# A four-layer transformer kernel: turning the attention probabilities two steps behind their scores instead of three

## What was changed

Two numbers change. `lag` is 2 for the differential attention too, so that round n turns step n - 2 and multiplies the values that end with step n - 3. The third group of clock-keeping matmuls, in round 2 where turning now starts, goes from 7 to 0. Nothing else is edited; what follows from `lag` (which step a round's turning waits for, the number of rounds, when a slot of exponentials may be written again) is computed from it.

```diff
-                self.lag = 3 if self.diff else 2
+                self.lag = 2
...
-                        keep_clock(((13, 0, 0) if A.mla else (9, 7, 7) if A.diff else (8, 8, 0))[n], STAT if A.mla else AUX)
+                        keep_clock(((13, 0, 0) if A.mla else (9, 7, 0) if A.diff else (8, 8, 0))[n], STAT if A.mla else AUX)
```

## What the kernel has to compute

```python
def diff_attn(q, k, v, lam):
    s = jnp.einsum("bqhmd,bkhmd->bhmqk", q.astype(F32), k.astype(F32)) * (B_QK_DIM ** -0.5)
    p = jax.nn.softmax(s, axis=-1)
    a = p[:, :, 0] - lam * p[:, :, 1]
    return jnp.einsum("bhqk,bkhd->bqhd", a, v.astype(F32))
...
        k_all = jnp.concatenate([k, k_c], axis=1)
        v_all = jnp.concatenate([v, v_c], axis=1)
        o = blocked_diff_attn(q, k_all, v_all, lam)
```

## The kernel as it stood

| | |
|---|---|
| time, median of 3 runs | 3563.87 us (3563.13 to 3563.88) |
| the profiled execution's own time | 3563.23 us |
| its span in the profile | 3561.4 us |
| mean granted TensorE clock | 0.992 of full speed |
| busy share of the span | PE 95%, DVE 57%, ACT 37%, POOL 12% |
| attention of layer 0 | about 290 to 385 us |
| attention of layer 1 | about 1234 to 1311 us |
| 1240 to 1270 us (30 us) | PE busy 22.41, DVE 23.05, ACT 19.43, POOL 21.56; clock 1.00 |
| 305 to 345 us (40 us) | PE busy 33.45, DVE 30.55, ACT 26.94, POOL 25.82; clock 0.96 |
| 385 to 395 us (10 us) | PE busy 8.56; clock 0.83 |

### Profiler output for the unedited kernel

One profiled execution on the slowest core, in us unless ns is written; L12 is line 12 of the kernel. 1 busy time (PEld: TensorE's weight loads), 2 busy tenths in 40 slices (PEclk: granted clock), 3 DMA queues, 4 the chain that ended last, 5 costly groups with the idle time before them and its releaser, 6 DMA issues.

```text
span 3561.4 us, 47397 instructions
## 1 busy us (share of the span) xinstructions
PE 3385.8 (95%) x18907; PEld 2755.0 (77%) x18907; DVE 2033.4 (57%) x3206; ACT 1310.7 (37%) x1974; POOL 426.7 (12%) x387
## 2 busy tenths in 40 slices
PE   7998999999999889999999889999999999999998
PEld 5776788888877667887887567888888866578886
DVE  3766456535557655868534756663555555564355
ACT  4346332212224454323233544321222545444233
POOL 2004450000000040000002541000000023200000
PEclk9999999999999999999999999999999999999999
DMA  5440133333322103546321112342432211123332
GB/s 188 139 136 13 43 59 120 131 99 126 125 62 72 48 2 107 189 160 202 105 58 42 25 37 61 110 138 90 130 128 68 57 36 32 32 77 99 96 100 73
DMA packets 477242, 321.87 MB, mean 90 GB/s; under 512 B 54872, under 2 KB 450558, under 8 KB 477024
## 3 DMA queue, kind: packets, MB, share of 16 engines
q1 hardware_dynamic: 467104, 304.13, 28.0%
q0 software_dynamic: 9920, 14.71, 1.6%
HBM read 313.20 MB, written 3.57 MB: 89 GB/s over the span
## 4 chain that ended last, share of the span: by engine, by line
PE 83%; DVE 8%; ACT 4%; issue 3%; DMA 1%; POOL 0%; SPq 0%; DVEq 0%; ACTq 0%; POOLq 0%
PE PS L1077 79%; PE PS L1389 3%; DVE CPROD L2707 2%; DVE TMP L2470 1%; DVE HL L2454 1%; DVE TMP L3008 1%; ACT BIG L1906 1%; DVE ATT L2541 1%; DMA RAW<-in_w_in 1%; ACT TMP L1832 1%; ACT SPH L1697 0%; DMA XSTG<-in_x 0%; ACT HH L1835 0%; ACT PTR L1884 0%; DVE CACC L2786 0%
## 5 line engine op out<-in xcount | busy, mean ns | idle before, releaser
L1077 PE MATMUL PS<-HH,SPH 128*128 128x512 f32 (+1 forms) x3424 | 1171.6, 355 | 32.5 <-ACT HH L1835 11.9
L1077 PE MATMUL PS<-HL,SPH 128*128 128x512 f32 (+1 forms) x3424 | 1132.8, 354 | 7.7 <-DVE HL L2454 7.4
L1077 PEld LDWEIGHTS PS<-HH,SPH 128*128 128x128 f32 x3424 | 650.0, 190 | 146.5 <-issue 34.2
L1077 PE MATMUL PS<-HH,SPL 128*128 128x512 f32 (+1 forms) x3424 | 737.0, 355 | 0.0
L1077 PEld LDWEIGHTS PS<-HL,SPH 128*128 128x128 f32 x3424 | 641.7, 190 | 101.6 <-DVE HL L2454 15.5
L2302 DVE TENSOR_TENSOR SPL<-RAW,SPH 128x1024 fp32r<-128x1024 f32 (+3 forms) x367 | 458.2, 1249 | 370.1 <-ACT SPH L1697 369.9
L1077 PEld LDWEIGHTS PS<-HH,SPL 128*128 128x128 f32 x3424 | 578.0, 190 | 97.8 <-issue 7.2
L1697 ACT ACTIVATE SPH<-RAW 128x1024 fp32r<-128x1024 f32 (+3 forms) x367 | 393.2, 1071 | 574.8 <-PE PS L1077 499.9
L1077 PE MATMUL PS<-MH,SPH 128*128 128x512 f32 (+1 forms) x1056 | 361.4, 355 | 0.8 <-ACT SPH L1697 0.8
L1077 PE MATMUL PS<-ML,SPH 128*128 128x512 f32 (+1 forms) x1056 | 358.6, 354 | 0.0
L2642 DVE SCALAR_TENSOR_TENSOR X<-PS,MOD,X 128x512 f32<-128x512 f32 (+1 forms) x144 | 95.3, 661 | 370.9 <-PE PS L1077 369.1
(11 more groups left out here) (339 smaller groups left out, 3555.3 us busy)
## 6 DMA issues: line engine op xcount, KB each, us to landing
MS<-in_mod_turned SPq DMA_DIRECT2D x144, 512.0 KB, 5.3
RAW<-in_l_w_up SPq DMA_DIRECT2D x88, 512.0 KB, 3.9
RAW<-in_w_gate SPq DMA_DIRECT2D x44, 512.0 KB, 4.2
RAW<-in_w_val SPq DMA_DIRECT2D x44, 512.0 KB, 4.2
RAW<-in_w_down SPq DMA_DIRECT2D x32, 704.0 KB, 4.8
RAW<-in_l_w_down SPq DMA_DIRECT2D x32, 704.0 KB, 4.7
RAW<-in_w_in SPq DMA_DIRECT2D x40, 512.0 KB, 4.4
MS<-in_w_mod SPq DMA_DIRECT2D x32, 512.0 KB, 4.7
```

Of the source, the lines that this page charges most:

```text
L1077: return pe.matmul(o, a, b, start=start, stop=stop)
```

## Expected

Attention was taken as bound by the chain from one step's scores to the next, closed through VectorE's subtraction at lag 2. Terms 11 + 9 + 13 - 2 = 31 us gave 3595 us, between 3580 and 3630.

## Timing with the edit

Change in run time: +2.1%.

The changed kernel took 3638.12 us (median, 3635.81 to 3640.32) against 3563.50 us before, each over four executions: 74.6 us slower, a ratio of 1.0206 (95% interval 1.0193 to 1.0218). The predicted 3595 us missed it by 43 us, and the range ended 8 us too low.

A forecast was written before the change was run, and what follows sets the result against it.

The forecast's parts named there:

- VectorE's subtraction becomes the last wait: Both attention stretches: turning ahead of scores n + 1 waits for step n - 2's subtraction, 4.54 us after scores; about 5.45 us each round.
- the sum is 31 us: Whole kernel: 11 us in layer 1, 9 and 13 in layer 0, less 2 for the drain.
- may add some tens of us: In or behind attention: idler TensorE may get a lower granted clock; some tens of us, widening only the upper side.
- layer 1 grows by 11 us: Layer 1's attention: six intervals grow by 1.67 us and six by 0.15 us, 11 us together.
- layer 0 grows by 22 us: Layer 0's attention, 17 intervals: three with values ahead of scores give 9 us, 14 others at mean 0.9 give 13.
- the drain gives back 2 us: End of attention: the drain loses a round but still waits for the last subtraction; 2 us credited at most.
- the case that the subtraction is ready in time: Rival: each layer's drain saves one round, about 4.5 us each, 3555 us; chance 0.02 for faster by over 0.2%.
- the seven removed matmuls are off the path: The seven small matmuls removed from round 2 were taken to be off the path, with no time in the sum.

## Afterwards

### Why the prediction was right in sign and too small

**Main cause.** Turning the probabilities two steps behind makes TensorE wait, in every round, for a subtraction on VectorE that itself follows the maxima of the scores just made. With only that wait taken away (the subtraction kept, its result written elsewhere and left out of the output) the two-step kernel took 3566.6 us, 1.0003 of the kernel before; with it, 3638.1 us. Of the 74.6 us, by an estimate worked out below, some 38 are the longer rounds and some 36 the lower clock that TensorE is granted behind its waits.

**That VectorE's subtraction becomes the last wait: right.** Scores' start to the subtraction's end was given as 4.54 us and measured 4.54; each round of layer 1 was given as 5.45 us and measured 5.46 wherever the clock was full.

**That the sum is 31 us: too small, mostly because the clock was left out of it.** The prediction said that an idler TensorE "may add some tens of us" and used this only to stretch the upper end; the middle counted nothing for it. The clock did fall. In the changed kernel it was 0.82 over 40 us of layer 1 and 0.50 over 10 us of layer 0, where before layer 1 had 1.00 throughout, and the same eight score matmuls took 2.93 us instead of 1.56. With 11 small matmuls filling each long wait, loop and all else unchanged, the kernel took 3608.8 us. So about 30 us of the loss are the clock's (28 by the two ratios to the kernel before). Some are left in the 44.7 us that remain: three filled rounds of layer 0 (4.4 us) and one values product of layer 1 (1.7 us) still ran slowly. By these figures an estimate of the loop's own cost at full clock is some 38 us, where the sum had 31, and of the clock's some 36, where the sum had nothing. The Trainium skill, page "TensorE: Matmul & The Clock Gate", section "What's actually happening", gives the two levels of the clock as 1.2 and 2.4 GHz; the 0.50 stretch here is the lower one. The same page of the Trainium skill, section "HAM oscillation — how this bites in real kernels", describes a loop whose waits for DMA lower the clock again and again, so that the work behind every one begins slow. The trace agrees in part, with a wait for VectorE in place of DMA: behind some waits of 3.12 us the six turning matmuls took 1.51 us instead of 0.85, but behind others of the same length, as the one that ended at 1309.43, they took 0.85.

**That layer 1 grows by 11 us: undersized.** It was counted as twelve intervals, six short and six long. There are thirteen, from the third scores to the last: before, they took 56.5 us, with eight short (3.69 to 3.78) and five long (5.30). With the clock held they took 70.9 us, 14.4 more. The error was to take two intervals in the middle as a sample of the whole, where the stretch's first four were all short.

**That layer 0 grows by 22 us: undersized by 3.** It was counted as 17 intervals, which are those from the third scores to the last: 73.4 us before, 101.4 with the waits filled; less 2.9 us for two slow fillings that is 25.1 us more. In three of them a values product also stands ahead of the scores. Such a round was given as 7.8 us and took 8.35, against 4.67 before (317.61 to 325.96 in the filled kernel), because there the subtraction is that of two context blocks, 1.53 us instead of 1.02; the three grew by 11.0 us, not 9. The other 14 grew by 14 us, not 13; the 0.9 us taken for each was not worked out from rows.

**That the drain gives back 2 us: wrong.** From the last scores' start to the end of the last values product layer 0 took 14.7 us before and 14.5 with the waits filled, layer 1 16.9 and 18.6, of which 1.7 us are the slow values product. In layer 1 the last turning waits for the last subtraction and starts 8.44 us after the last scores in both kernels, so the dropped round was not one that anything waited for. The forecast for the case that the subtraction is ready in time, one round less in each drain and 3555 us in all, doesn't hold either: with the wait taken away the kernel took 3566.6 us, and attention was only 0.7 and 1.6 us shorter than before.

**That the seven removed matmuls are off the path: not contradicted.** Removed alone, with three steps kept, the time was 3567.0 us beside 3564.6, a ratio of 1.0009 (0.9999 to 1.0018).

**What stays open.** Why the clock falls behind some waits of 3.12 us and not behind others, how much of the clock's cost is left in the filled kernel beyond the 6.1 us named above, and whether the 7.5 us outside the two attention stretches come from the change.

### What to carry to other kernels

A software pipeline's distance is a wait turned into slack: before shortening it, find the last result that the moved work needs and when in the round that result ends; if it follows the newest scores, the loop closes and each round costs the whole chain. When the sum says that TensorE will stand idle for some 3 us in each round, put the price of a lower clock into the middle of the forecast, not only into its upper end. And count the intervals of each kind over the whole stretch before multiplying a sample.

### What the runs showed of the hardware

A clock-keeping f32 matmul with 128 moving columns is two records, about 0.23 us at full clock; 22 calls took 5.0 us. Filling only helps while it ends inside the wait: 11 calls brought the two-step kernel from 3638.1 to 3608.8 us, 22 calls to 3645.9 us, at nearly the same mean clock (0.990 and 0.991). A fallen clock also slows what comes behind: the clock-keeping matmuls themselves, 22 records in 4.02 us instead of 2.72, can then outlast the wait that they fill, and the round took 5.97 us instead of 4.50.
